# Expert gate and up products turned round: tokens stationary, weights moving, all expert weights split in two

### Which function is being tuned?

```python
def swiglu(h, wg, wu, wd):
    return (jax.nn.silu(h @ wg) * (h @ wu)) @ wd

def moe_ffn(h, router_w, router_b, wg, wu, wd):
    ...
    out = jnp.zeros_like(tok)
    for e in range(N_EXPERTS):
        out = out + gate[:, e:e + 1].astype(tok.dtype) * swiglu(tok, wg[e], wu[e], wd[e])
    return out.reshape(bsz, t_new, d)
```

### What does the change do?

Gate and up now have the first 128 tokens stationary (high part hgH, low part hgL), with 512 weight columns moving (384 in the last of three chunks), as three float32r products. A unit is gate or up of one chunk, eight entries of 128 x 512 weights; with the 22 of down a pass has 70 entries, and all their high parts go through one ring of ten pieces. ScalarE makes the high parts; VectorE makes the low parts, GpSimd 13 of them in a pass. The last 32 tokens go through gate and up in plain float32, in column groups (gate_rest). The gated product then stands with tokens on the partitions and is transposed on TensorE (to_features), after which its high and low parts are made. A block of gate or up is now four row blocks of one chunk, with rows of 2 KB. The last 32 tokens' down products are taken in two groups instead of between the others. The core of the diff:

```diff
-NHIGH, AHEAD = 8, 3
+NCH, GENT, DUNITS = 3, 6 * KD, 2 * FB
+ENT = GENT + DUNITS
+NHIGH = 10
...
-        hg = over_gates("hg", [P, KD, CAP])
+        hgH = over_gates("hgH", [P, KD, MAIN], FR)
+        hgS = over_gates("hgS", [P, KD, REST])
...
+        high8 = sb("high8", [P, 8, DCOL], FR, over="hT")
+        high2 = sb("high2", [P, 2, DCOL], FR, over="oT_fourth")
+        highs = [high8[:, i, :] for i in range(8)] + [high2[:, i, :] for i in range(2)]
...
+        def entry_part(slots_of, final, e):
+
+            w = entry_width(e)
+            if e < GENT:
+                return slots_of[e // 4 % MSLOT][:, e % 4 * w:(e % 4 + 1) * w]
+            k, c = down_unit(final, e - GENT)
+            slot, at = down_slot(k)
+            return slots_of[slot][:, at + c * DCOL:at + (c + 1) * DCOL]
+
+        def entry_high(e):
+
+            return highs[e % NHIGH][:, 0:entry_width(e)]
+
+        def by_pool(e):
+            return NHIGH <= e < GENT and e % 3 == 2
...
-                        c0, w = (b // 2) * 256, min(256, FEXP - (b // 2) * 256)
-                        src = t_in[("moe_w_gate", "moe_w_up")[b % 2]][0, ds(e, 1)].rearrange("e (k p) n -> p (e k) n", p=P)
-                        src = src[:, :, c0:c0 + w]
-                        nk = KD
+                        c, nk = b // 4, KD // 2
+                        k0, w = b % 2 * nk, chunk_width(c)
+                        src = t_in[("moe_w_gate", "moe_w_up")[b // 2 % 2]][0, ds(e, 1)].rearrange("e (k p) n -> p (e k) n", p=P)
+                        src = src[:, k0:k0 + nk, c * DCOL:c * DCOL + w]
...
+            def pool_lows(n, entries):
+
+                for e in entries:
+                    pool.wait_ge(e_high, n * ENT + e + 1)
+                    pool.wait_ge(g_rest, n * 2 * NCH + e // KD + 1)
+                    G.tensor_tensor(entry_part(wslotR, False, e), entry_part(wslot, False, e), entry_high(e).bitcast(FP), ALU.subtract)\
+                        .then_inc(e_lowP, 1)
...
-                            for w, (done, used) in enumerate(((g_done, e_silu), (u_done, e_hid))):
-                                b = f - f % 2 + w
-                                if f % 2 == 0:
-                                    block_there(b)
-                                if f >= 2:
-                                    pe.wait_ge(used, n * FB + f - 1)
-                                width = 256 if f < FB - 1 else P
-                                c0 = (f % 2) * P
-                                for k in range(KD):
-                                    last = mm(ps[:, 2 * w + f % 2, 0:CAP], wslot[b % MSLOT][:, k * width + c0:k * width + c0 + P],
-                                              hg[:, k, :], start=(k == 0), stop=(k == KD - 1))
-                                last.then_inc(done, 1)
...
+                        def gate_rest(u):
+
+                            c, w = divmod(u, 2)
+                            cw = chunk_width(c)
+                            if u == 4:
+                                pe.wait_ge(e_hid, n * NCH + 1)
+                            for k in range(KD):
+                                if k % 4 == 0:
+                                    block_there(2 * u + k // 4)
+                                raw = wslot[(2 * u + k // 4) % MSLOT]
+                                for g in range(cw // P):
+                                    at = k % 4 * cw + g * P
+                                    last = mm(rest_gate(c, w)[REST * g:REST * (g + 1)], hgS[:, k, :], raw[:, at:at + P],
+                                              start=(k == 0), stop=(k == KD - 1))
+                            last.then_inc(g_rest, 1)
+
+                        def to_features(c):
+
+                            pe.wait_ge(e_hid, n * NCH + c + 1)
+                            for j in range(chunk_width(c) // P):
+                                nc.tensor.transpose(ps[:, c % 2, j * P:(j + 1) * P], sgM[:, j * P:(j + 1) * P], ident[:, :])
+                            nc.tensor.transpose(ps[:, 2 + c % 2, 0:P], sgS[:, :], ident[:, :]).then_inc(hidt_ready, 1)
+
+                        pe.wait_ge(hgl_ready, n + 1)
+                        gate_rest(0)
+                        for u in range(2 * NCH):
+                            c, w = divmod(u, 2)
+                            if u + 1 < 2 * NCH:
+                                gate_rest(u + 1)
+                            if c == 2:
+                                pe.wait_ge(hd_ready, n * NCH + 1)
+                            for k in range(KD):
+                                e = u * KD + k
+                                split, count = lows_done(n, e)
+                                pe.wait_ge(split, count)
+                                wh, wl = entry_high(e), entry_part(wslotR, final, e)
+                                for j, (h, a) in enumerate(((hgH, wh), (hgH, wl), (hgL, wh))):
+                                    last = mm(ps[:, 2 * w + c % 2, 0:chunk_width(c)], h[:, k, :], a,
+                                              start=(k == j == 0), stop=(k == KD - 1 and j == 2))
+                                last.then_inc(e_used, 1)
+                                if c and w == 0 and k == 3:
+                                    to_features(c - 1)
...
-                        for u, (k, c) in enumerate(down_units(final)):
-                            if c == 0 and k + AHEAD < FB:
-                                rest_product(k + AHEAD)
-                            pe.wait_ge(dn_split, n * DUNITS + u + 1)
+                        for k in range(8):
+                            rest_product(k)
+                        to_features(2)
+                        for u in range(DUNITS):
+                            k, c = down_unit(final, u)
+                            e = GENT + u
+                            if u == 5:
+                                for j in range(8, FB):
+                                    rest_product(j)
+                            if u == 1 and not final:
+                                pe.wait_ge(hgl_ready, n + 2)
+                            pe.wait_ge(e_low, lows_done(n, e)[1])
                             slot, at = down_slot(k)
-                            wh, wl = highR[:, u % NHIGH, :], wslotR[slot][:, at + c * DCOL:at + (c + 1) * DCOL]
+                            wh, wl = highs[e % NHIGH], wslotR[slot][:, at + c * DCOL:at + (c + 1) * DCOL]
                             for i, (h, w) in enumerate(((hidH, wh), (hidH, wl), (hidL, wh))):
                                 last = mm(ps[:, 4 + c, :], h[:, k, :], w, start=(k == i == 0), stop=(k == FB - 1 and i == 2))
-                            last.then_inc(dn_used, 1)
+                            last.then_inc(e_used, 1)
...
+                    def entry_split(n, e, final):
+
+                        b = entry_block(final, e)
+                        act.wait_ge(moe_full[b % MSLOT], moe_landed(n, b))
+                        A(entry_high(e), entry_part(wslot, final, e), ACT.Copy).then_inc(e_high, 1)
...
+                        def after_entry(e):
+
+                            if e + NHIGH < ENT:
+                                act.wait_ge(e_used, n * ENT + e + 1)
+                                entry_split(n, e + NHIGH, final)
+                            elif not final:
+                                act.wait_ge(e_used, n * ENT + e + 1)
+                                entry_split(n + 1, e + NHIGH - ENT, False)
...
+                        def high_hidden(c):
+
+                            nb = chunk_width(c) // P
+                            act.wait_ge(hidt_ready, n * NCH + c + 1)
+                            A(hidS[:, 4 * c:4 * c + nb, :], ps[:, 2 + c % 2, 0:nb * REST].rearrange("p (g n) -> p g n", g=nb), ACT.Copy)
+                            A(hidH[:, 4 * c:4 * c + nb, :], ps[:, c % 2, 0:nb * P].rearrange("p (g n) -> p g n", g=nb), ACT.Copy)\
+                                .then_inc(hidh_ready, 1)
...
+                    def gated(n, c):
+                        cw = chunk_width(c)
+                        dve.wait_ge(e_silu, n * NCH + c + 1)
+                        dve.wait_ge(e_used, n * ENT + 2 * KD * (c + 1))
+                        dve.wait_ge(g_rest, n * 2 * NCH + 2 * c + 2)
+                        V.tensor_tensor(sgM[:, 0:cw], ps[:, 2 + c % 2, 0:cw], sgM[:, 0:cw], ALU.mult)
+                        V.tensor_tensor(sgS[:, :], rest_gate(c, 1), sgS[:, :], ALU.mult).then_inc(e_hid, 1)
...
+                    def entry_low(n, e, final):
+
+                        dve.wait_ge(e_high, n * ENT + e + 1)
+                        if e < GENT:
+                            dve.wait_ge(g_rest, n * 2 * NCH + e // KD + 1)
+                        else:
+                            dve.wait_ge(rest_done, n * FB + down_unit(final, e - GENT)[0] + 1)
+                        V.tensor_tensor(entry_part(wslotR, final, e), entry_part(wslot, final, e), entry_high(e).bitcast(FP),
```

(181 more changed lines are left out.)

32 lines of the change are left out of this document (4 added, 28 removed).

### Where does the old version spend its time?

The page is one execution under the profiler, slowest core; times in us unless marked ns, Lnnn a source line. Parts: engine busy times, 40 slices in busy tenths (PEclk is TensorE's granted clock), DMA queues, the critical chain, the costliest instruction groups (busy, mean ns, idle before and its releaser), DMA issues.

```text
span 2224.6 us, 39031 instructions
## 1 busy us (share of the span) xinstructions
PE 2137.3 (96%) x15833; PEld 1909.1 (86%) x15833; DVE 940.5 (42%) x2119; ACT 652.7 (29%) x1252; POOL 271.2 (12%) x176
## 2 busy tenths in 40 slices
PE   5999999999999999999999999999999999999995
PEld 4777999777999999999888997778898889888993
DVE  4043923545443333334238705544513342333347
ACT  4233322231232222224233323321412332233223
POOL 1333442000000000002225430000010000000002
PEclk8999999979999999999999999979999999999998
DMA  8674321602242233223644220002679878887883
GB/s 311 235 252 129 95 76 39 195 1 70 86 123 74 75 108 95 62 81 113 207 151 134 77 76 15 1 31 90 200 235 276 264 241 263 258 267 253 258 283 101
DMA packets 276647, 328.27 MB, mean 148 GB/s; under 512 B 7806, under 2 KB 232716, under 8 KB 275964
## 3 DMA queue, kind: packets, MB, share of 16 engines
q1 hardware_dynamic: 268224, 303.41, 43.2%
q0 software_dynamic: 5632, 18.41, 2.5%
q10 hardware_dynamic: 2668, 4.71, 0.6%
HBM read 310.29 MB, written 26.16 MB: 151 GB/s over the span
## 4 chain that ended last, share of the span: by engine, by line
PE 92%; DVE 3%; ACT 2%; DMA 2%; issue 1%; POOL 0%; DVEq 0%; POOLq 0%; SPq 0%; ACTq 0%
PE ps L1439 17%; PE ps L1411 17%; PE ps L1085 16%; PE ps L1028 10%; PE ps L1424 6%; PE ps L937 5%; PE ps L1246 3%; PE ps L1232 3%; PE ps L1393 2%; PE ps L957 2%; PE ps L1210 2%; PE ps L1374 1%; PE ps L1467 1%; PE ps L1015 1%; DVE oT L2043 1%
## 5 line engine op out<-in xcount | busy, mean ns | idle before, releaser
L1085 PE MATMUL ps<-hH,slotsR 128*128 128x272 f32 x1536 | 294.1, 291 | 2.1 <-ACT oT L1648 2.1
L1439 PE MATMUL ps<-hR,wR 128*128 128x272 f32 x2016 | 253.0, 288 | 1.8 <-DVE wR L2195 1.8
L1439 PEld LDWEIGHTS ps<-hR,wR 128*128 128x128 f32 x2016 | 252.7, 188 | 2.0 <-issue 2.0
L1085 PEld LDWEIGHTS ps<-hH,slotsR 128*128 128x128 f32 x1536 | 245.2, 191 | 2.7 <-issue 2.7
L1085 PE MATMUL ps<-hL,slotsR 128*128 128x272 f32 x768 | 224.0, 292 | 0.0
L1411 PE MATMUL ps<-hg,slots 128*128 128x160 f32 x1536 | 214.8, 300 | 0.6 <-ACT hg L1744 0.6
L1411 PEld LDWEIGHTS ps<-hg,slots 128*128 128x128 f32 x1536 | 210.5, 190 | 4.7 <-issue 4.1
L2195 DVE TENSOR_TENSOR wR<-slots,wR 128x1024 fp32r<-128x1024 f32 (+1 forms) x76 | 82.4, 1085 | 247.4 <-ACT wR L1536 247.4
L1028 PE MATMUL ps<-slotsR,hH 128*128 128x250 f32 (+1 forms) x608 | 170.9, 281 | 0.0
L1028 PE MATMUL ps<-wz,hH 128*128 128x250 f32 (+1 forms) x568 | 164.1, 289 | 4.6 <-DVE hL L1888 4.6
L2309 DVE TENSOR_TENSOR hidX<-ps,sgy 128x160 f32<-128x160 f32 x88 | 28.6, 325 | 317.7 <-PE ps L1411 265.7
(11 more groups left out here) (390 smaller groups left out, 3600.7 us busy)
## 6 DMA issues: line engine op xcount, KB each, us to landing
w_more<-in_moe_w_down SPq DMA_DIRECT2D x32, 1024.0 KB, 5.3
slots<-in_w_in SPq DMA_DIRECT2D x24, 1024.0 KB, 5.2
slots<-in_moe_w_up SPq DMA_DIRECT2D x24, 1024.0 KB, 5.6
slots<-in_ada_w SPq DMA_DIRECT2D x19, 1024.0 KB, 7.2
slots<-in_w_in SPq DMA_DIRECT2D x18, 1000.0 KB, 6.7
slots<-in_moe_w_gate SPq DMA_DIRECT2D x16, 1024.0 KB, 5.8
w_more<-in_moe_w_gate SPq DMA_DIRECT2D x16, 1024.0 KB, 5.4
w_more<-in_moe_w_up SPq DMA_DIRECT2D x16, 1024.0 KB, 5.7
```

The costliest lines, as they stand in the source:

```text
L1085: last = mm(ps[:, 2 * out_pair + a, 0:HALF], w[:, c], r[:, n], start=(k == i == 0), stop=(k == KD - 1 and i == 2))
L1439: last = mm(ps[:, 2 * out_pair + h, 0:HALF], wR[:, buf, a, k * P:(k + 1) * P], rhs(k, b)[:, c], start=(first and k == 0 and i == 0), stop= ...
```

### What were the times without the change?

| what | value |
|---|---|
| median of three runs | 2225.75 us (2223.34 to 2231.22) |
| the profiled execution | 2226.74 us, its span 2224.6 us |
| TensorE (PE) busy | 2137.3 us, 96% of the span |
| VectorE, ScalarE, GpSimd busy | 940.5, 652.7, 271.2 us |
| chain that ended last, share of TensorE | 92% |
| ... by line 1411 (gate and up), 1424 (down), 1393 (last 32 tokens, down) | 17%, 6%, 2% |
| gate and up, mean of one instruction from start to end | 300 ns |

### What happened to the run time?

Run time went down by 1.7%.

The changed kernel takes 2188.26 us (median, 2183.82 to 2192.99) against 2225.64 us for the kernel before in the same measurement: a ratio of 0.9827, 95% interval 0.9805 to 0.985. That is 37.4 us less, where about 19 were forecast.

The account below looks back on a forecast made before the run. TensorE was taken to bound all eight passes: 48.0 us removed and 46.0 us added per pass, with perhaps 0.5 us more saved in the down part, about 20 us in all. Expected 2207 us, from 2184 to 2242 us.

Parts of the forecast that it names:

- That TensorE alone sets a pass: Expert stage: TensorE is busy all of a 71.90 us pass, so only its stream counts if the helpers keep up.
- The split products of gate and up: Gate and up, per pass: 96 products at 0.24 us and 48 at 0.18 us, 31.7 us added.
- The column groups of gate and up: Gate and up, last 32 tokens: 352 instructions of 30 to 37 ns, about 11.5 us added per pass.
- The case that had been feared: Gate and up column groups: 60 ns at 128 columns too, 21 us, pass 7 us longer, about 2281 us; no separate chance.
- The transposes: Gate and up, per pass: 14 transposes on TensorE at 0.13 us each, 1.8 us added.
- One microsecond in the gate part for changes between the forms: Gate and up, per pass: a guessed 1 us added for a dozen changes between fp32 and split products.
- the 46.0 forecast: Gate and up, per pass: sum of all added terms, 46.0 us, against 48.0 us removed.
- fewer such changes in the down part may give another 0.5 us: Down part, per pass: fewer changes between fp32 and split products may save another 0.5 us.
- Eight passes alike: Whole expert stage: the saving per pass was counted for all eight passes, about 20 us.
- 2.0 + 0.5 us a pass forecast: Each pass: 2.0 us less from gate and up, and perhaps another 0.5 us from the down part.

### Why the time fell by twice the forecast

The stage, from the first product of gate and up to the end, fell from 602.3 to 562.4 us for two reasons, each of which alone takes 16 us off it (586.2 and 586.3 us). First, gate and up need less of TensorE's time when the tokens are stationary: 44.6 us a pass instead of 48.0. Second, the last 32 tokens' down products were put into two groups, and each change of TensorE from whole-array products to column-group products and back had cost it about 0.35 us: the down part with the gather takes 21.6 us a pass instead of 23.96. With the grouping alone put into the old kernel, the kernel took 2208.64 us instead of the 2227.49 of the old kernel measured beside it, and a pass 69.96 instead of 71.97; with the grouping alone taken out of the new one it took 2207.75 us instead of 2188.26, and a pass 68.73 instead of 66.23. Together the two give 39.9 us, more than their sum, since the turned form without the grouping makes the last pass 5.7 us longer, and the grouping takes out seven such changes a pass in the turned kernel and six in the old.

Point by point:

- **That TensorE alone sets a pass** was right. It is busy for 66.23 of 66.23 us at granted clock 1.00, with ScalarE at 49.3, VectorE at 45.3 and GpSimd at 20.9 us beside it.
- **The split products of gate and up, 31.7 us by width from the down products' 0.24 us:** measured 31.79, right.
- **The column groups of gate and up, 11.5 us:** measured 11.15. The case that had been feared, 60 ns for an instruction with 128 columns as with 256, did not come: 64 of them take 1.88 us, 29 ns each. They are held by the columns they stream, not by their number.
- **The transposes, 1.8 us:** measured 1.68.
- **One microsecond in the gate part for changes between the forms:** counted twice. The rows that the other terms came from already held such changes. With the 0.35 us saved on the column groups and 0.1 on the transposes this makes the gate part 1.4 us shorter than the 46.0 forecast.
- **The step that failed: "fewer such changes in the down part may give another 0.5 us".** The mechanism was named and its size was not worked out: it gave 2.35 us a pass. The row to read was there: 71.97 us less 48.0 for gate and up left 24 us for 66 split products, eleven rest products and 1.1 us of gather. At 0.24 us a product, as the uninterrupted 24 ran, that is 15.8 us; at 0.48 us, as three together ran, 5.2 us. Together with the gather this is 22.1 us, and the missing 1.9 us are what the interleaving cost. The remaining half microsecond is spread over both kinds of product: the 66 split ones now take 15.5 us (3.48 and 11.99), the eleven others 5.0 (3.59 and 1.43).
- **Eight passes alike:** wrong for the last, which is written out and has other work of VectorE and GpSimd in it. It took 70.8 us, as before (70.9). With the first expert contribution of each token left out, which VectorE adds up in that pass, it took 66.9 us, in one run. The forecast had counted 2.5 us of gain there, too much, where the terms above it counted too little.

So the sum was nearly right about what was added (46.0 us forecast, 44.6 measured) and short on what was removed: 2.0 + 0.5 us a pass forecast, 3.4 + 2.35 measured, seven times instead of eight.

What a change of form costs can be seen in the new kernel's weight loads around the down part (start us, us, engine, line, what, and in brackets the idle time ahead):

```profile
1738.49 0.19 PEld L1496 LDWEIGHTS ps<-high,hgL 128*128 128x128 f32 x1
1738.67 1.29 PEld L1427 LDWEIGHTS ps<-ident,xg 80*128 80x128 f32 x16
1740.04 0.59 PEld L1455 LDWEIGHTS ps<-slots,hidS 128*32 128x32 f32 x16
...
1743.63 0.31 PEld L1479 LDWEIGHTS ps<-ident,sgM 128*128 128x128 f32 x3 [0.41 <-issue]
1743.91 0.14 PEld L1480 LDWEIGHTS ps<-ident,sgS 128*128 128x128 f32 x1
1744.02 0.19 PEld L1518 LDWEIGHTS ps<-high,hidH 128*128 128x128 f32 x1
...
1747.16 0.19 PEld L1518 LDWEIGHTS ps<-high,hidL 128*128 128x128 f32 x1
1747.70 0.59 PEld L1455 LDWEIGHTS ps<-w_more,hidS 128*32 128x32 f32 x16 [0.36 <-issue]
...
1749.13 0.19 PEld L1518 LDWEIGHTS ps<-high,hidH 128*128 128x128 f32 x1 [0.41 <-issue]
```

Around the second group of column-group products (line 1455) the loader stands idle for 0.36 us on the way in and 0.41 us on the way out. On the way into the first group, behind short transposes (line 1427), it is 0.08 us. What the four changes have in common is that the load starts only 0.07 or 0.08 us before the products ahead of it end in the chain that ended last: loads at 1740.04, 1743.63, 1747.70 and 1749.13, ends at 1740.12, 1743.71, 1747.77 and 1749.20. Between split float32r products and plain float32 transposes over all columns (1496 to 1427, 1480 to 1518) the load starts 0.34 and 0.27 us before that end (1739.01 and 1744.29), and there is no gap. So it looks as if the division of the array into columns costs, not the kind of number; that distinction is read from these rows and was not tried by a run. The Trainium skill says under "TensorEngine Tiling (Array Packing)", in "Key Properties" of Tiling Modes, that changing the tiling mode drains the engine. The rows agree, and by the runs a change there and back takes 0.34 to 0.36 us here.

### What carries over to other kernels?

Count how often TensorE goes into and out of column groups, and collect small column-group products into few runs: an edit of the order alone was worth about 19 us of the median time here, in the old kernel and, in part through its last pass, in the new one. To price a term that a change removes, divide the stage into its pieces and compare each with the longest uninterrupted run of the same product; what is missing is the cost of the interruptions. A last pass that is written out by itself has other work of the helpers in it and needs a sum of its own: here it gained nothing.

### What did the runs show of the hardware that was not expected?

Three column groups cost as much as four: 48 instructions of gate_rest in the 384-column chunk take 1.88 us, and so do 64 in a 512-column chunk. Each group's own stream of 16 instructions sets the time, so a fourth group costs nothing here.

VectorE and GpSimd slow each other when both make low parts. The timeline of the changed kernel, GpSimd first:

```profile
1708.23 5.14 POOL L899 TENSOR_TENSOR w_moreR<-w_more,high 128x512 fp32r<-128x512 f32 x3
...
1715.63 1.30 POOL L899 TENSOR_TENSOR w_moreR<-w_more,high 128x512 fp32r<-128x512 f32 x1 [2.27 <-ACT high L1846]
...
1710.44 3.47 DVE L2447 TENSOR_TENSOR w_moreR<-w_more,high 128x512 fp32r<-128x512 f32 x2
...
1713.98 1.30 DVE L2447 TENSOR_TENSOR w_moreR<-w_more,high 128x512 fp32r<-128x512 f32 x2
```

While GpSimd subtracts, two subtractions of VectorE take 3.47 us, 1.7 each; right after GpSimd has stopped, two take 1.30, as in the kernel before, where two took 1.29 with GpSimd idle. GpSimd needs 1.7 us each, where one begun later took 1.30. The Trainium skill, "SBUF — State Buffer", in "SBUF: two separate sides", says that a VectorE operation with two inputs in SBUF and a GpSimd operation that reads SBUF exclude each other on a shared pair of ports. The rows agree with that. In the loop it cost TensorE nothing, since it never waited there.
